# Last layer of a two-layer decoder trunk in hand-placed memory: loads moved into the recurrent stage, own columns by a register offset, an fp32r query product, and one block for the last steps

## The chip, the cores and the metric

The kernel runs on the 8 cores of one Trainium2 chip. Every core runs the same program. The first layer is computed in full by every core; of the last layer's expert step each core computes only its own 64 of the 512 tokens. The metric is the device time of the slowest core in microseconds (us), the median over runs.

## The reference, cut to what matters

```python
h = x                                              # (1, 512, 1024) float32
h = h + even_mixer(rmsnorm(h, even_norm_g), ...)   # two kinds of attention
h = h + peer_ffn(rmsnorm(h, ffn_norm_g[0]), ...)   # experts by product keys
h = h + odd_mixer(rmsnorm(h, odd_norm_g), ...)     # the recurrent layer
h = h + peer_ffn(rmsnorm(h, ffn_norm_g[1]), ...)
return rmsnorm(h, final_g)

def odd_mixer(h, ...):                             # D_RNN = 1280, ten blocks of 128 channels
    gate, xr = jnp.split(h @ w_in, 2, axis=-1)
    xr = conv4(xr) + conv_b                        # causal, per channel
    r = sigmoid(xr_block @ w_ra + b_ra); i = sigmoid(xr_block @ w_ri + b_ri)
    log_a = -8 * r * softplus(-lam); a = exp(log_a)
    u = sqrt(-expm1(2 * log_a)) * (i * xr)
    hs = scan over tokens of hs = a * hs + u
    return (gelu(gate) * hs) @ w_out

def peer_ffn(h, w_q, sub_keys, u_tab, v_tab):      # 8 heads, 128 x 128 = 16384 experts
    q = (h @ w_q).reshape(B, S, 8, 2, 128)
    s = einsum('bshcd,hckd->bshck', q, sub_keys)
    top 16 of each half, the best 16 of their 256 sums -> ids; g = softmax(best)
    act = gelu(h . u_tab[ids])                     # 128 experts of 1024 numbers for a token
    return sum over experts of (g * act) * v_tab[ids]
```

## The kernel before, in words

`build` runs the stages one after another: `even_layer`, `peer` (the experts of layer 0), `odd_layer`, `own_final`. A stage is a `Block` in which each engine (TensorE PE, VectorE DVE, ScalarE ACT, GpSimd POOL, and SP, which issues DMAs) has a queue of instructions written out by hand with semaphores. A block ends when all five queues have come to their end; only then does the next one begin. So a queue of SP that is still issuing DMAs holds all engines.

float32 products on PE are made either directly, or in three products of fp32r parts: `hi` is the operand rounded by a copy on ACT, `lo` the rest, subtracted on POOL or DVE.

The last layer goes through these blocks:

- `norm_block("odd_norm")`: RMSNorm of all 512 tokens, turned into `hi` and `lo` (channels on partitions). Its SP queue also makes the recurrent layer's first loads: `first_loads` issues three units of `w_in`, nine small vectors (four bytes an element) and the gate weights; `load_own` issues `own_block`, `own_token` and the store of h to `h_rows`.
- `odd_mix`: ten units of recurrent channels over all tokens, then five pairs of gate units for the core's own 64 tokens. For every unit ACT (`split`, L1114) and POOL (L1174) split the weights; PE makes 24 products (L1073 to L1075) and, one unit later, the two gate products (`products`, L1060); DVE copies the unit out of PSUM (L1244), convolves (L1249, L1253); ACT makes the sigmoids and tanh (`gates`), POOL the product with i (L1184); `scan` on DVE is run for units 0 to 3 beside units 6 to 9, and for the rest after them. DVE first computes `soft` and `neg` from lambda (`half_log1p`, 15 instructions on 10 columns). The core's own 64 of 512 columns are picked by eight multiply-adds with a one-hot vector `own_block`: `own_columns` (L1197, L1200; 16 instructions, 8 for hi and 8 for lo) and `own_states` (L1223, L1226; 16 instructions).
- `own_project`: its SP queue issues the rest of `w_out`, then the gain, the keys and four quarters of `w_q` (2 MB each); PE makes the output product of 10 rows of `w_out` (L1289); DVE adds it to the core's own rows (L1299).
- `own_norm`, `own_experts`: norm (L2346 to L2360) and transposes; the query product in plain float32 (L2453), its transposes, the scores; then the picks in two groups of two heads on DVE (`group`, L2518 to L2606), and the 128 gathered rows: `Gather.issue` on POOL (L1385) issues an indirect DMA of 128 rows of 4 KB into one of 14 slots (`rooms`), `Gather.use` on DVE makes a dot product (u rows, L1406) or adds a weighted row (v rows, L1414). The order is u 0 to 31, v 0 to 15, u 32 to 47, v 16 to 31, u 48 to 63, v 32 to 63. 64 tokens with eight heads lie as 128 rows with four heads each.
- `own_fold`, `own_final`: the two accumulators and the two halves of rows are added (one half moved by a DMA), the final norm, the store.

## Time and profile before

| | |
|---|---|
| median of 3 runs | 2301.03 us (2294.57 to 2302.12) |
| the profiled execution, its own time | 2295.03 us |
| its span, slowest core (core 0) | 2293.3 us |
| spans of the cores | 2255.6 to 2293.3 us |

The profile is of core 0. Times in the rows count from the start of its span. The odd layer's norm begins at about 1813 us, the recurrent stage at 1837 us, the last layer's gathers at 2067 us. "Idle before" in square brackets is the time in which the engine stood still ahead of an instruction, and what ended it; `PEq` or `POOLq` there is a block's end.

### The profile page before, as it was taken

Reading aid. Unit: us, or ns where it says so; the run is one execution under the profiler, and the core shown is the slowest. Engines: PE = TensorE matmul, PEld = TensorE weight load, DVE = VectorE, ACT = ScalarE, POOL = GpSimd, SP = SyncE. Lnnn points to the kernel's source line nnn. Section 1 sums busy time; section 2 is a strip of 40 time slices with the busy share of each in tenths; the row PEclk is TensorE's granted clock in tenths of the full one; section 3 lists DMA queues with packets and bytes.
Section 4 is the critical chain, followed back from the end, with each engine's and each line's share of the span. In section 5 each row is a group of like instructions: output and inputs, shape, how many; then the busy total and the mean of one; then the engine's idle time right before and its main releaser. Section 6 shows DMA issues by size and latency. Waiting matters only on the chain. (4 is left out here: it accounts for less than half of the span.)

```text
span 2293.3 us, 25715 instructions; the slowest of 8 cores (2255.6 to 2293.3 us)
## 1 busy us (share of the span) xinstructions
PE 1825.4 (80%) x9033; PEld 1513.1 (66%) x9033; DVE 1678.7 (73%) x2877; ACT 740.8 (32%) x1215; POOL 1203.8 (52%) x761
## 2 busy tenths in 40 slices
PE   5898998889999899969999999999999677560000
PEld 4686555779999899857777789888888655230000
DVE  3433455426999599939999999899989689428777
ACT  4133454333333344523333333333333346010000
POOL 2333533244545411047788868787777255107873
PEclk9876899889999778989999999999999899785555
DMA  4221000244434499979999999999999342528997
GB/s 113 65 67 35 1 1 20 72 149 137 137 112 124 149 300 307 294 262 322 314 319 335 329 313 324 328 329 337 335 315 339 57 141 71 184 85 278 327 325 260
DMA packets 249279, 476.36 MB, mean 208 GB/s; under 512 B 33472, under 2 KB 144576, under 8 KB 249152
## 3 DMA queue, kind: packets, MB, share of 16 engines
q1 hardware_dynamic: 193712, 272.85, 38.1%
q0 software_dynamic: 55440, 201.88, 26.7%
q8 instruction: 73, 1.20, 0.2%
q14 instruction: 54, 0.44, 0.1%
HBM read 432.34 MB, written 42.07 MB: 207 GB/s over the span
## 5 line engine op out<-in xcount | busy, mean ns | idle before, releaser
L2226 POOL TENSOR_TENSOR peer_dense_v_lo<-peer_dense_v,peer_dense_v_hi 128x1024 fp32r<-128x1024 f32 x128 | 333.5, 2606 | 223.0 <-ACT peer_dense_v_hi L2187 222.2
L2161 PE MATMUL bank<-peer_dense_v_hi,peer_dense_w_hi 128*128 128x512 f32 x768 | 309.0, 402 | 45.8 <-DVE peer_dense_w_lo L2264 39.6
L2162 PE MATMUL bank<-peer_dense_v_lo,peer_dense_w_hi 128*128 128x512 f32 x768 | 303.2, 395 | 0.0
L2163 PE MATMUL bank<-peer_dense_v_hi,peer_dense_w_lo 128*128 128x512 f32 x768 | 302.9, 394 | 0.0
L2264 DVE TENSOR_TENSOR peer_dense_w_lo<-peer_dense_w,peer_dense_w_hi 128x384 fp32r<-128x384 f32 x128 | 224.2, 1751 | 44.2 <-ACT peer_dense_w_hi L2193 42.3
L2187 ACT ACTIVATE peer_dense_v_hi<-peer_dense_v 128x1024 fp32r<-128x1024 f32 x128 | 135.9, 1062 | 323.2 <-PE bank L2163 254.1
L1385 POOL DMA_INDIRECT peer_gather_ring<-in_peer_u,peer_ids x128 | 161.8, 1264 | 130.7 <-DVE peer_gather_dots L1406 91.1
L2161 PEld LDWEIGHTS bank<-peer_dense_v_hi,peer_dense_w_hi 128*128 128x128 f32 x768 | 145.7, 190 | 103.2 <-issue 69.6
L1406 DVE CUSTOM_DVE_ANT_0 peer_gather_ring<-peer_gather_ring,peer_rows 128x1024 f32<-128x1024 f32 x128 | 187.6, 1482 | 19.9 <-DMA peer_gather_ring<-in_peer_u,peer_ids 19.9
L1414 DVE SCALAR_TENSOR_TENSOR peer_gather_acc<-peer_gather_ring,peer_gather_w,peer_gather_acc 128x1024 f32<-128x1024 f32 x126 | 186.4, 1508 | 19.3 <-DMA peer_gather_ring<-in_peer_v,peer_ids 15.8
L1585 PE MATMUL bank<-peer_hn_hi,peer_pick_w_hi 128*128 128x384 f32 (+1 forms) x496 | 178.9, 361 | 11.0 <-POOL peer_pick_w_lo L1691 6.6
L1586 PE MATMUL bank<-peer_hn_lo,peer_pick_w_hi 128*128 128x384 f32 (+1 forms) x496 | 177.6, 358 | 0.0
L1587 PE MATMUL bank<-peer_hn_hi,peer_pick_w_lo 128*128 128x384 f32 (+1 forms) x496 | 177.4, 358 | 0.0
L1385 POOL DMA_INDIRECT peer_gather_ring<-in_peer_v,peer_ids x128 | 158.2, 1236 | 28.7 <-issue 22.6
L1691 POOL TENSOR_TENSOR peer_pick_w_lo<-peer_u,peer_pick_w_hi 128x1024 fp32r<-128x1024 f32 x46 | 113.6, 2471 | 105.5 <-ACT peer_pick_w_hi L1634 105.5
L2163 PEld LDWEIGHTS bank<-peer_dense_v_hi,peer_dense_w_lo 128*128 128x128 f32 x768 | 146.0, 190 | 31.7
L2162 PEld LDWEIGHTS bank<-peer_dense_v_lo,peer_dense_w_hi 128*128 128x128 f32 x768 | 145.9, 190 | 27.4
L2150 PE MATMUL bank<-peer_hn_hi,peer_dense_u_lo 128*128 128x384 f32 x432 | 145.1, 336 | 0.0
L2148 PE MATMUL bank<-peer_hn_hi,peer_dense_u_hi 128*128 128x384 f32 x432 | 144.9, 335 | 0.0
L2149 PE MATMUL bank<-peer_hn_lo,peer_dense_u_hi 128*128 128x384 f32 x432 | 144.7, 335 | 0.0
L2193 ACT ACTIVATE peer_dense_w_hi<-peer_dense_w 128x384 fp32r<-128x384 f32 x128 | 66.0, 515 | 178.0 <-DVE peer_dense_w L2258 177.2
L516 POOL TENSOR_TENSOR proj_w_lo<-even_w_in,proj_w_hi 128x1024 fp32r<-128x1024 f32 (+1 forms) x23 | 54.6, 2378 | 101.4 <-ACT proj_w_hi L400 101.2
(446 smaller groups left out, 4559.3 us busy)
## 6 DMA issues: line engine op xcount, KB each, us to landing
peer_dense_v<-in_peer_v SPq DMA_DIRECT2D x64, 1024.0 KB
peer_dense_u<-in_peer_uT SPq DMA_DIRECT2D x27, 1024.0 KB
gate_matrix<-peer_gate_stage SPq DMA_DIRECT2D x12, 2048.0 KB
peer_dense_g<-gate_matrix SPq DMA_DIRECT2D x32, 768.0 KB
peer_u<-in_peer_uT SPq DMA_DIRECT2D x23, 1024.0 KB, 6.1
peer_gate_u<-in_peer_uT SPq DMA_DIRECT2D x14, 1024.0 KB
even_w_in<-in_even_w_in SPq DMA_DIRECT2D x22, 512.0 KB, 4.1
lru_w_in<-in_odd_w_in SPq DMA_DIRECT2D x20, 512.0 KB, 3.9
```

The costliest lines, as they stand in the source:

```text
L1385: pool.indirect_dma_start(self.ring[n % self.SLOTS], None, self.u_tab if side == "u" else self.v_tab, bass.IndirectOffsetOnAxis(ap=self.id ...
L1406: dve.tensor_tensor_reduce(row, row, self.rows[:, k // self.picks, :], 1.0, 0.0, ALU.mult, ALU.add, self.dots[:, k:k + 1]) \
L1414: dve.scalar_tensor_tensor(acc[:], row, w, acc[:], ALU.mult, ALU.add).then_inc(self.used, 1)
L1585: pe.matmul(o, wh, hi[:, k, tokens], start=(k == 0), stop=False)
L1586: pe.matmul(o, wh, lo[:, k, tokens], start=False, stop=False)
L1587: last = pe.matmul(o, wl, hi[:, k, tokens], start=False, stop=(k == KD - 1))
L2150: last = pe.matmul(o, ul, hi[:, k, tokens], start=False, stop=(k == KD - 1))
L2161: pe.matmul(o[:], wh, vh, start=(x == 0), stop=False)
L2162: pe.matmul(o[:], wh, vl, start=False, stop=False)
L2163: last = pe.matmul(o[:], wl, vh, start=False, stop=(x == NK - 1))
L2226: pool.tensor_tensor(v_lo[:, x % 2], v[:, x // 2 % 2, x % 2], v_hi[:, x % 2].bitcast(F32), ALU.subtract).then_inc(S["v_lo"], 1)
L2264: dve.tensor_tensor(w_lo[:, x % 2], w[:, x % 2], w_hi[:, x % 2].bitcast(F32), ALU.subtract).then_inc(S["w_lo"], 1)
```

## The change

The last layer is laid out by hand in memory (`placed`, `Region`, `OddMap`), so that a tile can lie where another one has been used up, and the blocks `own_project`, `own_norm`, `own_experts`, `own_fold` and the two of `own_final` become one, `own_layer`.

- The nine small loads of the recurrent layer are issued from SP in `even_project`, at unit 4; the vectors `soft` and `neg` are computed at the end of that block. `own_block` is gone.
- In `odd_mix` ACT copies the unit out of PSUM and makes the first tap (`first_tap`); DVE makes the other three. The own columns are taken by copies with a register offset `mine` (two for hi and lo, one for each part of the states).
- SP loads `w_out` in three parts (4, 3 and 3 rows, 2, 1.5 and 1.5 MB) and quarter 0 of `w_q` between the recurrent layer's own weights, and the keys and quarter 1 at the end. The first eight rows' product is made in `odd_mix`.
- `own_layer` loads quarters 2 and 3. The query product is made of fp32r parts: the stationary operand holds the 64 tokens' hi and lo side by side, the weights are split by ACT (hi, 16 pieces) and by DVE (lo of quarters 0 and 2) and POOL (lo of quarters 1 and 3). A product with two stacked identities (`ones`) turns the query and adds its two halves.
- The picks go head by head: groups 0 and 1 ahead of the gathers, groups 2 and 3 between uses 10 and 26. There are 28 slots. Gathers wait for all four query products, since their slots lie on the weights.
- The residual is added by the first v row of `Gather.use` (in both layers); the halves of rows are added after a copy on DVE; the square root's table is loaded ahead.

```diff
@@ even_project @@
                 W.load_unit(sp, n)
+                if n == W.SLOTS + 1:
+                    c.load_recurrent(sp, c.A)
...
+            decay_constants()
@@ odd_mix @@
-            sp.dma_start(w_first[:], w_first_dram).then_inc(w_first_loaded, 16)
+                if n == W.SLOTS + 1:
+                    sp.wait_ge(c.h_stored, 16)
+                    O.load_rows(sp, 0)
+                if n == W.SLOTS + 3:
+                    O.load_rows(sp, 1)
+                if n == NR + WS + 2:
+                    sp.wait_ge(S["unit"], NR)
+                    sp.wait_ge(S["own_hi"], 2)
+                    O.load_rows(sp, 2)
+                    O.load_q(sp, 0)
+            sp.wait_ge(S["product"], 2 * NR)
+            O.load_keys(sp)
+            sp.wait_ge(S["w_hi"], W.UNITS)
+            sp.wait_ge(S["w_lo"], W.UNITS)
+            O.load_q(sp, 1)
...
+            pe.wait_ge(S["ri"], 2 * NR - 2)
+            pe.wait_ge(S["yT"], 1)
+            O.project(c, pe, yT, 0, TURN)
...
+            def first_tap(n):
+                x, yn = xr[:, n % 2], y[:, n % 2, :]
+                act.wait_ge(S["unit"], n + 1)
...
+                act.activation(x[:, CONV_W - 1:], c.ps[n % UB][:], ACT.Copy).then_inc(S["xr"], 1)
+                act.wait_ge(S["xr"], n + 1)
...
+                act.activation(yn, x[:, 0:SEQ], ACT.Identity, scale=c.cw[:, 0, n:n + 1], bias=c.cb[:, n:n + 1]) \
+                    .then_inc(S["tap"], 1)
...
             for n in range(NR + 1):
+                if n < NR:
+                    first_tap(n)
                 split(n + WS)
...
+            mine = dve.value_load(c.own_token[0:1, 0:1], min_val=0, max_val=SEQ - OWN)
+            for own, x in ((own_hi, hi), (own_lo, lo)):
+                dve.tensor_copy(own[:], x[:, :, bass.ds(mine, OWN)].bitcast(F32)).then_inc(S["own_hi"], 1)
...
+            for n in range(4, TURN):
+                scan(n)
+            gated(0, 0, TURN)
+            for n in range(TURN, NR):
+                scan(n)
+            gated(1, TURN, NR)
@@ own_layer, TensorE @@
+            O.project(c, pe, yT, 8, NR).then_inc(S["summed"], 1)
...
+            product(0)
+            product(1)
...
+            turn(0)
+            turn(1)
+            scores(0)
+            scores(1)
+            product(2)
+            product(3)
@@ own_layer, GpSimd @@
+            for j in range(PIECES):
+                split_lo(pool, 1, j, S["lo_p"])
+            pool.wait_ge(S["normed"], 1)
...
+            for j in range(PIECES):
+                split_lo(pool, 3, j, S["lo_p"])
+            pool.wait_ge(S["q"], 4)
...
+                G.issue(pool, n)
@@ own_layer, VectorE @@
+            for j in range(EARLY):
+                split_lo(dve, 0, j, S["lo_v"])
+            dve.wait_ge(c.own_landed, 16)
+            dve.wait_ge(S["summed"], 1)
...
+            for g in range(2):
                 group(g)
...
             for n in range(G.N):
+                if n in (THIRD_AT, FOURTH_AT):
+                    g = 2 if n == THIRD_AT else 3
+                    group(g)
...
                 G.use(dve, n)
...
+            dve.tensor_tensor(acc[0][:], acc[0][:], acc[1][:], ALU.add).then_inc(last, 1)
+            dve.wait_ge(last, 1)
+            dve.tensor_copy(other[own], acc[0][OWN:P, :]).then_inc(last, 1)
+            dve.wait_ge(last, 2)
+            dve.tensor_tensor(acc[0][own], acc[0][own], other[own], ALU.add).then_inc(last, 1)
```

## Rows read from the trace of the kernel before

**Rows 1.** The page's head and its part 1.

```profile
span 2293.3 us, 25715 instructions; the slowest of 8 cores (2255.6 to 2293.3 us)
...
PE 1825.4 (80%) x9033; PEld 1513.1 (66%) x9033; DVE 1678.7 (73%) x2877; ACT 740.8 (32%) x1215; POOL 1203.8 (52%) x761
```

**Rows 2.** Windows: stretch, length, busy us (instructions) by engine, PEclk, DMA share, GB/s.

```profile
1892.00:1926.00 34.00, 32.36 (x122) 22.43 (x123) 30.88 (x31) 22.29 (x32) 17.81 (x8) 1.00 0.21 62
...
1996.00:2008.00 12.00, 0.00 (x0) 0.00 (x0) 0.68 (x2) 0.00 (x0) 0.00 (x0) 0.64 1.02 356
...
2102.00:2140.00 38.00, 0.00 (x0) 0.00 (x0) 27.07 (x39) 0.22 (x1) 30.07 (x27) 0.50 0.97 314
```

**Rows 3.** Timeline of SP's queue in the last layer: start us, us.

```profile
1815.75 1.20 SPq L981 DMA_DIRECT2D lru_lam<-in_odd_lam  x1
...
1836.14 0.43 SPq L77 DMA_DIRECT2D h_rows<-h  x1
...
1979.12 28.53 SPq L2655 DMA_DIRECT2D own_w_q<-in_peer_w_q  x4
```

**Rows 4.** Timeline of DVE, from the norm to the own rows' sum.

```profile
1822.23 6.15 DVE L192 SCALAR_TENSOR_TENSOR odd_hn_lo<-bank,odd_norm_gT,odd_hn_hi 128x512 fp32r<-128x512 f32 x8 [2.76 <-ACT odd_hn_hi L166]
1837.05 0.06 DVE L1228 MEMSET lru_xr<- 128x6 f32 x1 [8.67 <-PEq L123]
...
1843.14 2.31 DVE L216 TENSOR_TENSOR lru_q<-lru_z 128x10 f32<-128x10 f32 x1
...
1995.39 1.29 DVE L1299 TENSOR_TENSOR own<-bank,own 128x512 f32<-128x512 f32 x2 [20.30 <-PE bank L1289]
```

**Rows 5.** Timeline of PE in the recurrent stage, the output product and the query product.

```profile
1840.62 0.77 PE L1073 MATMUL bank<-odd_hn_hi,lru_w_hi 128*128 128x512 f32 x1 [14.19 <-ACT lru_w_hi L1114]
...
1899.69 1.02 PE L1060 MATMUL bank<-lru_y,lru_wa 128*128 128x512 f32 x2
...
1907.01 1.02 PE L1060 MATMUL bank<-lru_y,lru_wa 128*128 128x512 f32 x2
...
1923.47 1.13 PE L1060 MATMUL bank<-lru_y,lru_wa 128*128 128x512 f32 x2 [0.88 <-DVE lru_y L1253]
...
1981.16 14.13 PE L1289 MATMUL bank<-odd_w_rest,odd_yT 128*128 128x512 f32 x32 [0.36 <-DMA odd_w_rest<-in_odd_w_out]
...
2040.83 7.08 PE L2453 MATMUL bank<-own_w_q,own_hnT 128*64 128x512 f32 x16
```

**Rows 6.** Timeline of POOL: the last splits, and the gathers' issues.

```profile
1941.03 14.37 POOL L1174 TENSOR_TENSOR lru_w_lo<-lru_w_in,lru_w_hi 128x1024 fp32r<-128x1024 f32 x5
...
2066.87 1.00 POOL L1385 DMA_INDIRECT h<-in_peer_u,own_ids  x1 [49.77 <-DVE own_ids L2599]
...
2088.73 1.99 POOL L1385 DMA_INDIRECT h<-in_peer_u,own_ids  x1 [0.30 <-issue]
```

**Rows 7.** Groups of instructions from 1700 us on: busy us, mean ns, idle before.

```profile
L1174 POOL TENSOR_TENSOR lru_w_lo<-lru_w_in,lru_w_hi 128x1024 fp32r<-128x1024 f32 x20 | 52.9, 2654 | 71.1 <-ACT lru_w_hi L1114 71.1
...
L1414 DVE SCALAR_TENSOR_TENSOR own_gather_acc<-odd_w_rest,own_gather_w,own_gather_acc 128x1024 f32<-128x1024 f32 x36 | 46.0, 1286 | 8.1 <-DMA odd_w_rest<-in_peer_v,own_ids 7.3 <-DVE own_gather_w L1401 0.8
...
L1114 ACT ACTIVATE lru_w_hi<-lru_w_in 128x1024 fp32r<-128x1024 f32 x20 | 21.0, 1054 | 46.3 <-PE bank L1075 27.4 <-PEq L123 9.6 <-DMA lru_w_in<-in_odd_w_in 5.3
```

**Rows 8.** Timeline of DVE, the first group of picks: its first instruction and its ids.

```profile
2052.46 0.88 DVE L2518 MAX8 own_picks_top_v<-own_picks_sc 128x8 f32<-128x128 f32 x4 [37.81 <-ACT own_picks_sc L2497]
...
2066.42 0.18 DVE L2599 CAST own_ids<-own_picks_idf 128x32 uint32<-128x32 f32 x1
```

**Rows 9.** Timeline of DVE and SP at the end.

```profile
2274.60 2.52 DVE L1414 SCALAR_TENSOR_TENSOR own_gather_acc<-h,own_gather_w,own_gather_acc 128x1024 f32<-128x1024 f32 x2
...
2289.56 0.54 SPq L2691 DMA_DIRECT2D out_own<-final_o  x1
```

**Rows 10.** Timelines of SP and DVE in the first layer's projection.

```profile
29.81 17.71 SPq L265 DMA_DIRECT2D even_w_in<-in_even_w_in  x4
...
206.68 2.80 DVE L495 SCALAR_TENSOR_TENSOR even_Kn_lo<-bank,even_Kn_hi 64x512 fp32r<-64x512 f32 x4 [3.50 <-ACT even_Kn_hi L423]
```

923 lines of the change are left out of this document (462 added, 461 removed).

## The prediction, made before the changed kernel was timed

> **What bounds the kernel now.** I read the head of the page and its busy shares first [rows 1]: no engine is busy through the span, so the shares say little, and the layer that the change touches has to be read by stage. The windows give that [rows 2]: beside units 6 to 9 of the recurrent stage TensorE is busy 32.4 of 34 us at the full clock, so that stretch is its own work; from 1996 to 2008 every engine stands still while the DMA engines move 356 GB/s; from 2102 to 2140 the DMA engines are 97% busy at 314 GB/s, so the gathers are bound by transfer. The timelines of the single engines then show what ends each wait. The chain that ended last holds only the last instructions of the page, so I follow the waits by hand.
>
> Four places are waits and not work. (1) The norm's last instruction on DVE ends at 1822.23 + 6.15 = 1828.38, and DVE's next starts at 1837.05 after 8.67 us at a block's end [rows 4]. In between only SP works: its small loads are issued from 1815.75 to 1836.57 [rows 3]. (2) The recurrent stage's tail: the last unit's product is done at 1923.47 - 0.88 = 1922.59 [rows 5], the own rows' sum starts at 1995.39 [rows 4], 72.8 us later. (3) The sum ends at 1996.7, but SP is issuing the query weights from 1979.12 to 2007.65 [rows 3] and holds the block. (4) The query product takes 7.1 us a quarter [rows 5], all four come before the picks, whose first group of two heads takes 2066.60 - 2052.46 = 14.1 us to its ids [rows 8]; the first gather is issued at 2066.87 [rows 6]. From there the gathers take 210.2 us, to 2277.12, and the end 16.2 us, to 2293.3 [rows 1, 9].
>
> **The change part by part.** All terms are against the profiled execution (span 2293.3, own time 2295.03; the median, 2301.03, lies 6.0 above it).
>
> *First layer.* The nine vectors take some 12 us of issue on SP, now after load 4 of the projection. There four loads are spread over 17.7 us [rows 10], about 6 us apart, with three buffers of lead; one gap hides 6 us, the lead the rest. I take 0; with the lead gone it is 6. At that block's end 15 DVE instructions on 10 columns follow the last one, which ends at 209.5 [rows 10]. An instruction of this size took 0.18 us when POOL was only issuing [rows 8] and 2.31 beside POOL's subtraction [rows 4]. POOL has nothing left to subtract there: 15 x 0.2 = **+3** (bound above: two held once each, +7). In the expert step of layer 0 one of two additions of 128x1024 goes; nothing lies beside it but PE's last products: **-1**, between 0 and -1.3 (the nearest row of this size is 1.29 [rows 7]).
>
> *Norm to recurrent stage.* SP's queue now needs two or three small rows fewer than 10 us after 1815.75, so DVE's end at 1828.38 decides, plus the 0.4 us of a block's end: start at 1828.8 instead of 1837.05, **-8.3**.
>
> *Ten units.* Before, 1837.05 to 1922.59: 85.5 us. Two starts of the product with wa, one unit apart, lie 7.32 us apart (1899.69, 1907.01 [rows 5]): 5.6 for the unit, 1.7 for its gate products, PE without a gap. In the first units DVE was the slower one, with 16 column picks beside the convolution, and the lambda chain stood ahead of them. After: 3.6 us from the stage's start to the first product, as before (1837.05 to 1840.62), 10 x 7.32 less one pair of gate products (1.7), and 4 us: 3 for products at the lower clock at first, 1 for ACT, which now has the first tap behind its two batches of exponentials. 3.6 + 73.2 - 1.7 + 4 = 79.1: **-6.4**. Bounds: without the 4 it is -10.4; if POOL holds DVE's taps for 2.31 us in each of six units beyond PE's slack, +7.5.
>
> *Last unit to the own rows' sum* (before 72.8). Counted from the last unit's end. SP issues unit 16's weights at +6, then 1.5 MB of w_out and 2 MB of w_q, then unit 17: 4.5 MB at 356 GB/s [rows 2] is 12.6 us, so unit 17 lands at +19. What was hidden (1 MB after the last unit) is now ahead of three splits. ACT splits 17, makes the last roots (2.4), splits 18 and 19: +25.5. POOL's subtractions take 2.65 each [rows 7], the last ends at +29.5; before, five of them took 14.37 in a row and ended at 1955.4, +32.8 [rows 6]. Last pair, gelu, transposes: 5 us, +34.5. DVE has left off the 16 own_states instructions and is done before. Then 16 of the 20 output products, 14.13/16 = 0.88 each [rows 5]: 14.1, +48.6, block's end +49. In the new block the sum waits for four more products (3.5), and for three of DVE's lo pieces, which wait for ACT's table load and pieces of 1.05 [rows 7]: +7.3. Sum at +56.3: **-16.5**. Bounds: 11 us less if the big loads cost nothing and the output product is covered by the last splits; 6 more if ACT and POOL fall behind once more.
>
> *Own rows' sum to first gather* (before 71.5, of which 12.7 are (3)). Sum, squares, root, Newton steps, scaling: 5.5 us of DVE, but POOL subtracts four pieces (2.65 each) beside it, and a DVE instruction can wait for a whole one (2.31 us for 10 columns [rows 4]); I take half of 10.6: 10.5 together. The Trainium skill (SBUF — State Buffer, Who interferes with whom) states that the port pair of VectorE and GpSimd is an exclusive lock held for a whole instruction, also when VectorE reads two SBUF inputs and GpSimd reads. The row agrees. If each of the four pieces held DVE in full, it would be 5.3 us more, and the forecast 2239. Transposes, the hi part on ACT, the lo part on DVE: 4.5. Two quarters of 16 products of 512 columns at 5.6/24 = 0.23 us: 7.4, and 2 for PE after standing still: 9.4. Copy, turn, place, scores: 3.8. A group of one head: the small instructions stay, the large halve: 8.5 of 14.1, and 3 beside POOL's last quarter: 11.5. Sum 39.7: **-31.8**. The other branch, quarter 3 (POOL's pieces, then the product, for which the gathers wait), ends within about 3 us of it. Bounds: -40 with no contention at all, -22 with all of it.
>
> *Gathers.* 128 transfers of 0.52 MB at 314 GB/s [rows 2] are 214 us; the stage takes 210.2. DVE's 64 dot products and 64 additions of 1.29 [rows 7] with two groups among them stay below that. More slots change little where the engines are 97% busy: **-1** (-5 to +6).
>
> *End.* 16.2 before. Two additions, the copy, squares, root, Newton steps, scaling: 7.3; store and rest 4.0 as before (2289.3 to 2293.3 [rows 1, 9]): 11.3, **-4.9**. Two block ends, one DMA and one table load go.
>
> Sum: 3 - 1 - 8.3 - 6.4 - 16.5 - 31.8 - 1 - 4.9 = -66.9. 2301.0 - 66.9 = **2234**.
>
> **The rivals.** *Little contention* (0.15): the 4 us in the ten units, the 5 and 3 us beside POOL and 5 us of the late loads don't come: 17 us less, 2217. For it: 0.18 us against 2.31 shows that most of a small instruction's time is waiting; against it: POOL has more to do than before. *Everything gets in the way* (0.2): POOL's subtractions hold DVE's taps in the units (+14) and the norm (+5), 2253. For it: the chain on 10 columns was held by just this. *The other side* (0.03): POOL's issue becomes the bound of the gathers. At 2088.73 an issue takes 1.99 + 0.30 us [rows 6], one of eight such while DVE makes dot products without a gap. 128 x 2.29 = 293 instead of 210, +83: 2317. It decides from a mean spacing of (210.2 + 66.9) / 128 = 2.16 us; now it is 1.64. For it: the picks between uses 10 and 26 leave DVE behind, so dot products run without gaps for longer. Against it: as soon as POOL is slower than DVE, DVE stands still and issues are quick again. The same section of the Trainium skill states that a VectorE instruction with two SBUF inputs doesn't hold a GpSimd instruction that only writes; by it the 1.99 would not be DVE's doing and this rival falls, while the trace shows the long issues just in DVE's gapless stretch. *The change doesn't do what it says* (0.02): the loads under the recurrent stage keep so much from its own weights that only the place of the wait changes. 16 MB would have to move at a third of the rate; within 0.3% of before.
>
> **How the numbers follow.** My forecast has 0.6, its own range is 2222 to 2246. The two neighbours lie at 2217 and 2253; with the bounds of the terms beyond them, 2213 to 2257 leaves out some 2 in 10. What this measurement can tell from no change is about 0.3%, 7 us. Only the third and fourth rival reach 2294: faster 0.95, same 0.02, slower 0.03.
>
> **What the profile after would show.** The stage after the norm starts 8 us sooner, with no idle time at a block's end there; PE without gaps from unit 1 on, starts of wa products 7.3 us apart; a wait of ACT for w_in behind the two large loads near unit 17; the own rows' sum 55 to 58 us after the last unit; the first gather 38 to 42 us after that; the gathers again at 310 to 330 GB/s; 11 us after the last use. Wrong I would be if the units' spacing is above 8 us, if the first gather waits for quarter 3 by more than 5 us, or if the gathers' spacing changes.

## The result and the profile after

The changed kernel took 2277.7 us (median of 6 runs, 2262.47 to 2366.57) where the kernel before took 2302.12 beside it; the ratio is 0.9847, 95% interval 0.9817 to 0.9878. Ratios leave out the executions in which one half of the chip ran at a lower clock; the medians hold them, and the profiles of two edited kernels below, `late_loads` (cores 4 and 5 above all) and `picks_alone` (cores 4 to 7), come from such executions. The forecast was 2234.0, range 2213 to 2257: the sign is right, the time outside the range. Timed twice more, each time on chip 5, the ratio was 0.9771 (0.9705 to 0.9836) and 0.9855 (0.9813 to 0.9897). So the change gives some 1.5 to 2.3%, 35 to 53 us, and not 67.

The head of the changed kernel's page. Its slowest core is core 3, whereas it was core 0 before [rows 1]; core 0 ends at 2246.5.

```profile
span 2260.8 us, 25761 instructions; the slowest of 8 cores (2218.1 to 2260.8 us)
...
PE 1788.7 (79%) x9049; PEld 1495.6 (66%) x9049; DVE 1654.6 (73%) x2866; ACT 770.1 (34%) x1264; POOL 1198.4 (53%) x772
```

One core of one execution proved a poor ruler, so I took the same points from the timelines of all eight cores in three profiles of each kernel. Means in us; the forecast is the term of its sum:

| stretch | before | after | moved by | forecast |
|---|---|---|---|---|
| start to layer 0's attention | 202.0 | 204.8 | +2.7 | +3 |
| to the last norm's start | 1601.7 | 1605.0 | +3.3 | -1 |
| to the recurrent stage | 21.2 | 15.3 | -5.8 | -8.3 |
| to the own rows' sum | 158.8 | 141.7 | -17.1 | -22.9 |
| to the first gather | 67.9 | 41.4 | -26.5 | -31.8 |
| to the last use | 212.3 | 218.1 | +5.8 | -1 |
| to the end | 16.4 | 11.6 | -4.8 | -4.9 |
| all | 2280.3 | 2237.9 | -42.3 | -66.9 |

The metric takes the slowest core. It lies 16 us above the mean of the cores before (2293.3, 2299.0 and 2296.7) and 19 us above it after (2260.8, 2261.5 and 2249.6), and after the change it is core 3 each time. So the slowest core moved by 39 us in the mean of the three profiles.

**Norm.** Timelines of SP and DVE on core 0, answering to [rows 3, 4]. SP is through at 1829.3; the DVE instruction that ends the norm is followed by the next block 0.34 us after it, where 8.67 us lay before.

```profile
1827.21 2.07 SPq L96 DMA_DIRECT2D h_rows<-h  x1
```
```profile
1828.69 5.85 DVE L211 SCALAR_TENSOR_TENSOR odd_hn_lo<-bank,odd_norm_gT,odd_hn_hi 128x512 fp32r<-128x512 f32 x8 [2.76 <-ACT odd_hn_hi L185]
1834.88 0.06 DVE L1348 MEMSET lru_xr<- 128x6 f32 x1 [0.34 <-PEq L142]
...
1848.39 4.35 DVE L1359 SCALAR_TENSOR_TENSOR lru_y<-lru_xr,lru_cw,lru_y 128x512 f32<-128x512 f32 x3 [9.56 <-ACT lru_y L1262]
...
1953.65 1.22 DVE L1345 TENSOR_TENSOR odd_yT<-bank,lru_s 128x1024 f32<-128x1024 f32 x1
...
1976.59 1.28 DVE L2710 TENSOR_TENSOR own<-bank,own 128x512 f32<-128x512 f32 x2
```

**Units and tail.** Timeline of PE on core 0, answering to [rows 5]. Most products with wa lie 7.2 to 7.3 us apart as forecast (1860.13, 1867.39), but two gaps are 10.2 and 8.7 us, behind ACT's batches of exponentials, so PE does not run without gaps, as the forecast had it. The product that follows the tenth unit comes at 1915.86, so the units took 80.5 us from 1834.88 (forecast 79.1). From there to the sum it is 61.2 us (forecast 56.3). The output product starts at 1956.44, 41.0 after the last unit, where I had 34.5.

```profile
1860.13 1.02 PE L1178 MATMUL bank<-lru_y,lru_wa 128*128 128x512 f32 x2
...
1867.39 1.12 PE L1178 MATMUL bank<-lru_y,lru_wa 128*128 128x512 f32 x2
...
1915.86 1.13 PE L1178 MATMUL bank<-lru_y,lru_wa 128*128 128x512 f32 x2 [0.42 <-DVE lru_y L1359]
...
1956.44 7.13 PE L1099 MATMUL bank<-h,odd_yT 128*128 128x512 f32 x16
...
1970.74 3.67 PE L1099 MATMUL bank<-odd_w_last,odd_yT 128*128 128x512 f32 x8 [0.30 <-PEq L1130]
```

What came late is seen on POOL, ACT and SP of the same core: POOL waits 6.91 us for a split of ACT, which is busy with its batch of exponentials and the first taps; therefore SP, which waits for POOL, issues the big loads only at 1925.45 (+10.0 after the last unit, forecast +6), and ACT then stands 6.37 us for the weights behind them (until +26.7, forecast +19).

```profile
1922.16 2.75 POOL L1306 TENSOR_TENSOR lru_w_lo<-lru_w_in,lru_w_hi 128x1024 fp32r<-128x1024 f32 x1 [6.91 <-ACT lru_w_hi L1234]
...
1946.70 5.28 POOL L1306 TENSOR_TENSOR lru_w_lo<-lru_w_in,lru_w_hi 128x1024 fp32r<-128x1024 f32 x2 [0.28 <-ACT lru_w_hi L1234]
```
```profile
1942.16 1.06 ACT L1234 ACTIVATE lru_w_hi<-lru_w_in 128x1024 fp32r<-128x1024 f32 x1 [6.37 <-DMA lru_w_in<-in_odd_w_in]
```
```profile
1925.45 0.53 SPq L1079 DMA_DIRECT2D odd_w_last<-in_odd_w_out  x1
1926.03 0.48 SPq L1083 DMA_DIRECT2D own_w_q<-in_peer_w_q  x1
```

**Sum to first gather.** DVE on core 0: instructions on one column take 1.56 and 2.26 us beside POOL's subtractions (the reciprocal ahead of them, in a gap of POOL's, 0.16).

```profile
1980.94 0.16 DVE L2695 RECIPROCAL own_a_r<-own_a_std 128x1 f32<-128x1 f32 x1 [0.27 <-ACT own_a_std L2541]
1981.13 1.56 DVE L2697 TENSOR_TENSOR own_a_r<-own_a_r 128x1 f32<-128x1 f32 x1
1982.72 2.26 DVE L2699 SCALAR_TENSOR_TENSOR own_a_r<-own_a_r,own_a_ms 128x1 f32<-128x1 f32 x1
1985.02 2.26 DVE L2701 SCALAR_TENSOR_TENSOR own_a_r<-own_a_r,own_a_r 128x1 f32<-128x1 f32 x1
1987.32 1.28 DVE L2719 SCALAR_TENSOR_TENSOR own_b_hn<-own,own_a_r,own_gain 128x1024 f32<-128x1024 f32 x1
```

The first gather follows at 2018.82, released by the ids and by nothing of the last two quarters (answering to [rows 6]):

```profile
2018.82 1.00 POOL L1425 DMA_INDIRECT own_room_a<-in_peer_u,own_a_ids  x1 [6.34 <-DVE own_a_ids L2684]
```

**Gathers.** While the transfers run they run as before: 328 GB/s from 2060 to 2098 on core 0 at a DMA share of 0.99 [rows 2]. But on core 3 DVE's third group of picks, which starts at 2041.6 between uses 9 and 10, took 35.7 us, where it takes 9.1 on cores 0, 2, 4, 5, 6 and 7. Its timeline shows no long instruction, only idle time between small ones. The first 18 instructions, up to 2044.7, run without a pause, though three of them wait for the one before; from there on idle time lies ahead of nearly every instruction that waits for the one before it:

```profile
2050.33 0.28 DVE L2643 MAX8 own_d_best<-own_e_cand 128x8 f32<-128x112 f32 x1 [5.62 <-remote]
...
2054.37 0.28 DVE L2647 MAX8 own_d_best<-own_e_rest 128x8 f32<-128x112 f32 x1 [2.00 <-issue]
...
2063.83 0.42 DVE L2654 TENSOR_SCALAR own_d_sh<-own_d_best_i 128x16 uint32<-128x16 uint32 x1 [4.66 <-remote]
...
2066.01 0.17 DVE L2657 TENSOR_SCALAR own_d_shf<-own_d_sh 128x16 f32<-128x16 uint32 x1 [1.75 <-remote]
...
2068.19 0.17 DVE L2661 TENSOR_TENSOR own_d_ab<-own_d_shf 128x16 f16<-128x16 f32 x1 [1.93 <-remote]
...
2071.22 0.17 DVE L2665 SCALAR_TENSOR_TENSOR own_d_ab<-own_d_shf,own_d_best_i 128x16 f16<-128x16 f32 x1 [2.76 <-remote]
```

ACT is late too: its conversion at 2047.11, for which it needs DVE's indices, comes 2.6 us after the last of them was written, so this is not a matter of DVE alone. POOL then runs out of free buffers and stands 11.06 us, and later 12.25; at the end DVE works off what has landed, with the DMA engines nearly still. Timeline of ACT, of POOL, and the windows of the last 20 us (columns as in [rows 2]), all on core 3:

```profile
2039.08 0.38 ACT L2524 ACTIVATE own_c_sc<-bank 128x256 f32<-128x256 f32 x1 [9.10 <-remote]
2047.11 0.23 ACT L2529 ACTIVATE own_a_top_f<-own_a_top_i 128x32 f16<-128x32 uint32 x1 [7.65 <-remote]
```
```profile
2078.93 1.68 POOL L1425 DMA_INDIRECT own_room_a<-in_peer_v,own_a_ids  x1 [11.06 <-DVE own_a_dots L1446]
...
2110.93 1.68 POOL L1425 DMA_INDIRECT own_room_c<-in_peer_u,own_a_ids  x1 [12.25 <-DVE own_a_dots L1446]
```
```profile
2229.00:2249.00 20.00, 0.00 (x0) 0.00 (x0) 19.96 (x18) 0.00 (x0) 0.00 (x0) 0.50 0.07 26
```

**End.** 11.6 us, answering to [rows 9]: the last use ends at 2234.9 on core 0, SP issues the store at 2241.97, the core ends at 2246.5.

### The profile page after: what moved, and what is told of

It reads as the page before. It is cut to its first block and busy times, and to the rows that moved or that the text cites. A ratio compares the mean times of both kernels' runs of the same rounds, so it can differ in the third digit from the quotient of the medians.

```text
span 2260.8 us, 25761 instructions; the slowest of 8 cores (2218.1 to 2260.8 us)
## 1 busy us (share of the span) xinstructions
PE 1788.7 (79%) x9049; PEld 1495.6 (66%) x9049; DVE 1654.6 (73%) x2866; ACT 770.1 (34%) x1264; POOL 1198.4 (53%) x772
## 3 DMA queue, kind: packets, MB, share of 16 engines
q1 hardware_dynamic: 193456, 272.58, 39.4%
## 5 line engine op out<-in xcount | busy, mean ns | idle before, releaser
L1425 POOL DMA_INDIRECT peer_gather_ring<-in_peer_u,peer_ids x128 | 154.7, 1209 | 133.3 <-DVE peer_gather_dots L1446 96.9
L1458 DVE SCALAR_TENSOR_TENSOR peer_gather_acc<-peer_gather_ring,peer_gather_w,peer_gather_acc 128x1024 f32<-128x1024 f32 x126 | 199.3, 1606 | 25.4 <-DMA peer_gather_ring<-in_peer_v,peer_ids 23.6
L1446 DVE CUSTOM_DVE_ANT_0 peer_gather_ring<-peer_gather_ring,peer_rows 128x1024 f32<-128x1024 f32 x128 | 176.7, 1393 | 27.5 <-DMA peer_gather_ring<-in_peer_u,peer_ids 26.5
L1425 POOL DMA_INDIRECT peer_gather_ring<-in_peer_v,peer_ids x128 | 160.3, 1252 | 26.7 <-issue 22.0
L2207 PEld LDWEIGHTS bank<-peer_dense_v_hi,peer_dense_w_lo 128*128 128x128 f32 x768 | 145.7, 190 | 31.8
L1629 PEld LDWEIGHTS bank<-peer_hn_hi,peer_pick_w_hi 128*128 128x128 f32 x496 | 94.2, 190 | 17.2 <-issue 7.6
```

What stands on the lines that cost most here:

```text
L1425: pool.indirect_dma_start(self.ring[n % self.SLOTS], None, self.u_tab if side == "u" else self.v_tab, bass.IndirectOffsetOnAxis(ap=self.id ...
L1446: dve.tensor_tensor_reduce(row, row, self.rows[:, k // self.picks, :], 1.0, 0.0, ALU.mult, ALU.add, self.dots[:, k:k + 1]) \
L1458: dve.scalar_tensor_tensor(acc[:], row, w, acc[:], ALU.mult, ALU.add).then_inc(self.used, 1)
L1629: pe.matmul(o, wh, hi[:, k, tokens], start=(k == 0), stop=False)
L2207: last = pe.matmul(o[:], wl, vh, start=False, stop=(x == NK - 1))
```

## The experiments

Theory A: the forecast's missing 25 us are layer 0's spread, the late loads behind ACT's taps, POOL's subtractions in DVE's way, and small dependent instructions that stall while gathers are in flight. In short, a *stall* below is idle time of an engine ahead of an instruction whose inputs are ready. The rivals: the change itself makes layer 0 longer (theory B in the expectations); more gathers in flight crowd the stage; two cores are slow by themselves. All lengths below are means of the eight cores of one profile unless a core is named.

### The two kernels again: how far is one execution from another?

No edit. Before, second and third profile:

> The unchanged kernel of before, profiled a second time: it leaves nothing out. It asks how far one execution's landmarks stand from another's, above all where layer 0 ends. In the first profiles the last norm starts at 1799.2 us (mean of the cores) before and at 1811.3 after. Theory A (the 12 us are the spread of layer 0's expert step, whose transfers run at 310 to 328 GB/s with the DMA engines 94 to 99% busy, and no effect of the change): here the norm starts anywhere from 1795 to 1812, and the changed kernel's second profile falls in the same span. Theory B (they are the change's, by its addresses or its one addition less): here 1799 within 3, and the changed kernel again 1811 within 3. The gather stage (first issue to last use, 211.3 before): 211 within 4 on both theories.

> The kernel of before, a third profile, on one chip with the next three. Theory A (layer 0's length is spread): from the attention's start to the last norm anything from 1596 to 1611 us (mean of the cores), as before 1596 and 1608. Theory B (the changed kernel is longer there by its own doing): 1596 to 1602, and the changed kernel beside it 1606 to 1611.

After, second and third profile:

> The changed kernel unchanged, profiled a second time and timed in five rounds. Theory A on the last norm's start (spread of layer 0): anywhere from 1795 to 1812; theory B (the change's): 1811 within 3. For the gathers: in the first profile cores 1 and 3 took 33.2 and 35.7 us for the third group of picks, where the other six took 9.1, with 1.2 to 5.6 us idle ahead of each small instruction that waits for the one before it. If that belongs to these cores whenever gathers run, two or so cores show it again and the gather stage is 216 to 220 in the mean; if it was an accident of that execution, every group takes 9 to 10 and the stage is 211 to 214. Ratio to the kernel before 0.982 to 0.988.

> The changed kernel, a third profile, timed beside the two combined ones. Theory A: attention's start to last norm 1598 to 1611, theory B: 1606 to 1611 and at least 5 more than the kernel of before on this chip. Cores 1 and 3 stall in their third group again, 25 us and more; the stage of the gathers 216 to 219, cores 1 and 3 some 10 above the rest; ratio to before 0.978 to 0.986.

Measured, from the attention's start to the last norm: before 1595.8, 1607.8, 1601.4; after 1606.6, 1607.6, 1600.8. On one chip in one batch the third profiles have 1601.4 and 1600.8. The second pair, also of one batch, has 1607.8 and 1607.6. The 12 us of the first pair (1799.2 and 1811.3 at the norm) were mostly spread of the expert step; theory B falls. The attention's start moved by 1.3, 3.6 and 3.3 us in the three pairs, 2.7 in the mean, as forecast. The ratio of the second pair's batch, 0.9771, lies below the 0.982 to 0.988 that was expected; that of the third, 0.9855, lies inside. The stall is no accident: the third group on cores 1 and 3 takes 33.2 and 35.7, 34.4 and 24.7, 41.2 and 26.7 us. Their gather stage is 227.1 in the mean of the three profiles, that of the other six cores 215.1; before it is 210.7 and 212.9. Also before, the second group, which runs beside the first 14 gathers, takes 14.8 to 18.5 us on cores 1 and 3 and 14.7 or 14.8 elsewhere: the trace of before showed the stall, in small.

### Fewer gathers in flight; the groups first; the groups alone

```diff
+    rooms = rooms[:14]
```

> The changed kernel with 14 buffers for the gathers in place of 28, as before the change. Theory A (more gathers in flight than before make each wait between small dependent instructions long, and crowd the start of the stage): the stalls in groups 2 and 3 go, and the stage falls from about 218 to 211 to 214, the kernel 4 to 7 us faster than the changed one. Rival (the stalls come from gathers running at all, and the deeper ring is the cover that lets the transfers go on beneath the picks): the same stalls, less cover, the DMA engines idle while the groups run, and the stage grows to 225 to 235 on the cores that stall, the kernel 0 to 10 us slower than the changed one.

Measured: third group 15.3 and 21.1 us on cores 1 and 3, stage 217.8. Ratio to before 0.9763 (0.9671 to 0.9855), against 0.9771 for the changed kernel in that batch. Neither theory holds as it stands: the stalls are shorter and not gone, and the stage is neither 211 to 214 nor 225 and more. Fewer gathers in flight shorten the stall, and the thinner cover seems to give it back: the DMA share of core 3 falls to 0.81 from 40 to 80 us after its first gather (changed kernel: 0.99).

```diff
-    THIRD_AT, FOURTH_AT = 10, 26
+    THIRD_AT, FOURTH_AT = 0, 0
```

> The changed kernel with the third and fourth group of picks ahead of the first dot product, in place of between uses 10 and 26; POOL still issues the first gather as soon as the first group's ids are there, and ACT does the fourth group's two small functions ahead of the first gelu. Theory A (small dependent instructions stall only once the gathers have run for some 10 us): the groups come sooner and mostly escape; the cores that stalled gain 10 to 15 us of the stage, the others nothing, the kernel 3 to 8 us faster. Rival (they stall from the first gather on): the same 33 us a group on the same cores, now with all 28 buffers filled and POOL standing: stage 5 to 20 us longer on these cores. If no core stalls in any of these runs, all four kernels' stages are within 3 us of each other.

Measured: third group 19.9, 29.8, 20.2 and 30.5 us on cores 0 to 3, stage 220.1, ratio 0.9765 (0.9704 to 0.9825). The rival is right: there is no shelter right behind the first gathers, and two more cores stall (the fourth group, too, takes 15.3 and 14.6 us on cores 0 and 2).

```diff
+            pool.wait_ge(S["ids"], GROUPS)
             for n in range(G.N):
```

(with the groups first, as above)

> The changed kernel with all four groups of picks ahead of the first dot product, and POOL issues no gather before the fourth group's ids are there. Theory A (DVE's small dependent instructions stall because gathers are in flight, on some cores): every group takes 9.1 us (the first 12.7) on all eight cores, also on cores 1 and 3; the first gather comes 27 to 28 us later (68 to 70 us after the sum), and the stage from first gather to last use shrinks to 207 to 212 in the mean, cores 1 and 3 no longer than the others. So the kernel is about 20 us slower, and the stage's 6 us over the kernel before are the picks'. Rival (cores 1 and 3 are slow by themselves, with or without gathers): they take 25 to 35 us for their third group here too. Rival for the stage (it is 218 long for another reason, as the final gain's load or the ring's order): 215 to 220.

Measured: groups 2 to 4 take 9.1 us on all cores, 1 and 3 too; first gather 70.3 after the sum; ratio 0.9887 (0.983 to 0.9944). Core 3 of this kernel, timeline of DVE, the instructions that stalled above (one line further down in this file):

```profile
2024.91 0.17 DVE L2655 TENSOR_SCALAR own_d_sh<-own_d_best_i 128x16 uint32<-128x16 uint32 x1
...
2025.19 0.18 DVE L2658 TENSOR_SCALAR own_d_shf<-own_d_sh 128x16 f32<-128x16 uint32 x1
...
2025.48 0.18 DVE L2662 TENSOR_TENSOR own_d_ab<-own_d_shf 128x16 f16<-128x16 f32 x1
```

So the groups stall only when gathers are in flight; the cores by themselves do not do it. The stage missed its forecast of 207 to 212 in the mean (220.4): 211 to 217 us on six cores, core 3 with 212.5 among them, but 234.7 and 243.9 on cores 0 and 1. There DVE stood still later, without any group of picks, so a stall is not bound to the picks; the waits of core 1 in that stage:

```profile
DVE own_room_a L1446 <- issue: 23.1, 17, 3.0
DVE own_d_acc L1458 <- remote: 15.5, 1, 15.5
...
DVE own_a_dots L1446 <- issue: 8.1, 13, 1.3
```

The last of these lines tells something of the cause. It is the reading of the accumulator, the second half of each dot product (one `tensor_tensor_reduce` in the program), and the program has no wait ahead of it. On cores 2 and 4 to 7 no such reading was held in any of the 18 profiles; on core 1 here 13 were, for 8.1 us. So late semaphores alone don't make the stall.

### The groups later

```diff
-    THIRD_AT, FOURTH_AT = 10, 26
+    rooms = rooms[:20]
+    THIRD_AT, FOURTH_AT = 26, 58
```

> The changed kernel with the third and fourth group of picks ahead of uses 26 and 58 in place of 10 and 26, and 20 gather buffers, so that the ids are still there in time. In the changed kernel the third group, which starts 23 us after the first gather, takes 25 to 37 us on two cores, the fourth, 77 us after it, only 12 to 13. Theory A (the stall belongs to the first 50 to 60 us, in which POOL fills all buffers): both groups take 9 to 14 everywhere, the stage of cores 1 and 3 falls from 223 to 230 to 213 to 218, the mean from 218 to 214 to 216. Rival (it strikes the first group behind the gathers' start, whenever it comes): the third group again 20 us and more on these cores, their stage 220 and more.

Measured: core 1: 17.3 us for the third group, stage 216.6; core 3: 25.2 and 19.0, stage 224.9; stage 216.9 in the mean; ratio 0.9826 (0.9796 to 0.9855). Both groups were expected at 9 to 14 us on every core; core 1's third, 17.3, is shorter than in the changed kernel (33 to 41), core 3's, 25.2, is not (25 to 36), and the fourth group now takes 14.7 and 18.5 us on cores 0 and 2 as well. The mean of the stage is 1 us below the changed kernel's.

### The late loads and the first tap

```diff
-                if n == NR + WS + 2:
...
+            sp.wait_ge(S["unit"], NR)
+            sp.wait_ge(S["own_hi"], 2)
+            O.load_rows(sp, 2)
+            O.load_q(sp, 0)
             sp.wait_ge(S["product"], 2 * NR)
```

> The changed kernel, but SP issues the last three rows of w_out and the first quarter of the query weights behind the last of the twenty w_in loads, in place of ahead of unit 17's. In the changed kernel ACT waits 6.4 us for unit 17's weights, which land 26.8 us after the last unit ends (forecast: 19), and POOL's last subtraction ends at +36.6 (forecast: 29.5). Theory A (the scans are next): ACT's wait goes, POOL ends at +30, but DVE's chain of scans, which ends with the first part of yT at +39.5 without a gap, hardly moves; the own rows' sum comes 2 to 4 us sooner (mean of the stage after its start 141.9 now, then 138 to 140). Rival (the splits alone set the end): 6 to 7 us sooner, 135 to 136. Rival of the other side (the late loads are now missed by the output product or the first quarter's splits): 142 or more.

Measured: stage's start to the sum 140.8 (changed kernel 141.7). On core 0 POOL's last subtraction ends at 1935.81, 30.2 after the last unit (36.6 in the changed kernel), as both theories had it, and ACT's wait for w_in in the tail is 2.50 us instead of 6.37. But the output product starts at 1944.08, 38.5 after the last unit (41.0), because it needs yT, whose first part DVE's chain of scans ends at 38.4 after the last unit (39.4 in the changed kernel). And a part of these 2.5 us is lost again: TensorE, which had stood 2.23 us, made the first 16 products in 9.99 us in place of 7.13, at a granted clock of 0.50, the lower of its two levels (1.2 of 2.4 GHz), where the changed kernel has 1.00. Timelines of DVE and PE and the window behind the product's start, all on core 0:

```profile
1942.76 1.23 DVE L1344 TENSOR_TENSOR odd_yT<-bank,lru_s 128x1024 f32<-128x1024 f32 x1
```
```profile
1944.08 9.99 PE L1099 MATMUL bank<-h,odd_yT 128*128 128x512 f32 x16 [2.23 <-issue]
```
```profile
1944.00:1949.00 5.00, 4.92 (x6) 2.19 (x7) 4.72 (x6) 0.00 (x0) 0.00 (x0) 0.50 1.02 368
```

Cores 3 and 5 do the same after 2.95 and 2.97 us of standing; core 2 stood 2.98 and kept 1.00. In the mean of the cores the product starts 2 us sooner (119.6 after the stage's start instead of 121.5) and the sum 1 us, on cores 0 to 3 alone 3 and 1.6, where 2 to 4 were expected for the sum. 1 us is also no more than the changed kernel's own profiles and cores leave open (141.3 to 141.9 by profile, 137.6 to 144.6 by core). So a transfer that was late by 8 us was worth 2 or 3 at the product's start and less at the sum: the next chain lay close behind it. The ratio, 0.9707 (0.9635 to 0.9778), was taken without the changed kernel on that chip, so it says little of this edit; the same holds for the ratios of `picks_alone` above and of the next kernel.

```diff
@@ odd_mix, ScalarE @@
-                if n < NR:
-                    first_tap(n)
@@ odd_mix, VectorE @@
-                dve.wait_ge(S["tap"], n + 1)
+                dve.wait_ge(S["unit"], n + 1)
...
+                dve.tensor_copy(x[:, CONV_W - 1:], c.ps[n % UB][:]).then_inc(S["xr"], 1)
...
+                dve.tensor_scalar(yn, x[:, 0:SEQ], c.cw[:, 0, n:n + 1], c.cb[:, n:n + 1], ALU.mult,
+                                  ALU.add).then_inc(S["tap"], 1)
```

> The changed kernel with the copy of a unit out of PSUM and the first tap of the convolution on DVE again, as before the change, in place of ACT. In the changed kernel the starts of the wa products lie 7.3 us apart, but 10.2 at ACT's first batch of exponentials and 9.0 at its second; the tenth unit's comes 89.4 us after the stage's start. Theory A (ACT's batches delay the taps): with the taps on DVE these two gaps shrink to 7.5 to 9, but DVE, held by POOL's subtractions (4.3 us for three taps that take 2.3 alone), now needs 7 to 8.5 us a unit, with scans up to 11: tenth wa product at 88 to 92, sum within 2 us of 141.9. Rival 1 (ACT is the cause and DVE has room): 3 to 5 us sooner. Rival 2 (DVE is full, moving the tap was worth it): 5 to 10 us later.

Measured: 137.4 instead of 141.7, the first rival. On core 0 products with wa come 7.2 to 7.7 us apart through the seventh, without the gap of 10.2 us; later gaps are 8.3, 9.1 and 10.6, so the tenth comes hardly earlier (89.7 instead of 90.6), but ACT's splits do: SP issues the big loads 84.6 us after the stage's start on core 0, where the changed kernel has 90.6. The move of the copy and of one tap to ACT, a part of the change, costs 4 us of this stretch. Ratio 0.9799 (0.9717 to 0.9881).

### The query product in plain fp32

```diff
-                    pe.matmul(o, hnT[:, k, :], O.w_hi[:, i, k, :], start=(k == 0), stop=False)
-                    last = pe.matmul(o, hnT[:, k, :], O.w_lo[i][:, k, :], start=False, stop=(k == KD - 1))
+                    last = pe.matmul(c.ps[Q_BANK[i]][:], hnT[:, k, :], O.w[i][:, k, :], start=(k == 0), stop=(k == KD - 1))
```

(and no splits of the weights or of the rows)

> The changed kernel with the query product in plain fp32 again: eight matmuls a quarter on the loaded weights in place of sixteen on their hi and lo parts, no splitting on ACT, POOL or DVE, and both halves of the transposed rows hold the same values. Block, loads and picks stay. 7.1 us a quarter in place of 3.7. Theory A (the splits cost about what the faster product gives, by DVE's small instructions held at 1.56 to 2.26 us beside POOL's subtractions, group 0 at 12.7 in place of 9.1, and the lo pieces ahead of the sum): from the start of the recurrent stage to the sum 2 us less, the norm 5 us less, two quarters 7 more, the first group 3.5 less; first gather then waits for the fourth quarter: 39 to 43 us after the sum, where the changed kernel has 41.4, and the kernel within 0.3% of the changed one. Rival (the split product is worth what it looks): 7 us for the first two quarters and 7 for the other two, 48 to 55 us from sum to first gather, 10 us slower.

Measured: stage's start to the sum 139.6 (141.7), sum to first gather 42.4 (41.4), 182.0 together in place of 183.1: the split product is worth nothing here. There is no ratio for this kernel, so this rests on its one profile. DVE on core 2 of this kernel, the norm's small steps:

```profile
1943.33 1.29 DVE L2685 TENSOR_TENSOR own<-bank,own 128x512 f32<-128x512 f32 x2 [14.75 <-PE bank L1099]
...
1946.54 0.16 DVE L2674 TENSOR_TENSOR own_a_r<-own_a_r 128x1 f32<-128x1 f32 x1
1946.73 0.16 DVE L2676 SCALAR_TENSOR_TENSOR own_a_r<-own_a_r,own_a_ms 128x1 f32<-128x1 f32 x1
1946.93 0.16 DVE L2678 SCALAR_TENSOR_TENSOR own_a_r<-own_a_r,own_a_r 128x1 f32<-128x1 f32 x1
1947.13 1.28 DVE L2694 SCALAR_TENSOR_TENSOR own_b_hn<-own,own_a_r,own_gain 128x1024 f32<-128x1024 f32 x1
```

From the sum to the scaling it is 3.8 us, in the changed kernel 10.7: seven us, most of them behind POOL. By the Trainium skill (SBUF — State Buffer, Who interferes with whom) VectorE and GpSimd share a port pair under an exclusive lock held for an instruction; this pair of traces agrees, with 0.16 against 1.56 to 2.26 us. The first group of picks takes 9.1 instead of 12.7. Both together pay for the slower product. The gather waits here for the fourth quarter, which the next edit removes, since the first 16 buffers don't lie on the weights any more:

```diff
-            pool.wait_ge(S["q"], 4)
             for n in range(G.N):
+                if n == 16:
+                    pool.wait_ge(S["q"], 4)
```

> The plain fp32 query product of before on the changed kernel, as in the run ahead of this, and the gathers' first 16 buffers are issued without a wait for the fourth quarter's product: these lie where the hi parts of the weights stood, which this kernel does not have. There the first group's ids were ready 9.1 us after its start, and the gather came 5.8 us behind them. Theory A: sum to first gather 36 to 37.5 us in place of 42.4 (changed kernel: 41.4), the stage unchanged (216 to 219), the kernel 5 to 8 us faster than the changed one. Rival (the gathers' transfers slow the last two quarters or the second group, or the stage is bound by what the third group waits for): the first gather at 37, and the stage 4 to 6 us longer, so nothing gained.

Measured: sum to first gather 39.2, on core 4 37.0, stage 216.2, ratio 0.9795 (0.9764 to 0.9826). TensorE's granted clock was lower in this batch's profiles (0.80 from 1860 to 1900 on a core of the kernel with the later groups, where the changed kernel has 0.93 at the same point), and lengths in which PE sets the pace are some us longer in it (stage's start to the sum: 146.2 here, 147.2 with the later groups). Of the 5.8 us that the gather had waited, 3.3 are gained; 36 to 37.5 was expected.

### The vectors in the norm again

```diff
         def loads(sp):
-            W.first_loads(sp)
+            W.load_unit(sp, 0)
+            W.load_unit(sp, 1)
+            c.load_vectors(sp, A)
+            W.load_unit(sp, 2)
+            W.load_gates(sp)
             c.store_rows(sp)
```

> The changed kernel, with the eight small vectors (all but lam) loaded on SP in the norm of layer 1 again, between unit 1's and unit 2's weights, as before the change; lam and its constants stay in the first layer. Theory A (SP's issues of these vectors, some 14 us in its queue, were what held the norm's block open): from the norm's start to the recurrent stage 15.4 becomes 18 to 23 (before: 18.4 to 23.7 by core, mean 20.9 and 21.6), the kernel 3 to 8 us slower than the changed one. Rival (something else shortened it, as one addition less or the moved lambda chain): it stays at 15 to 16. For the first layer: the attention starts at 202.5 to 204 in place of 204.7 if the loads cost it something, else unchanged.

Measured: norm to recurrent stage 18.8, by core 16.1 to 21.5, where the changed kernel has 15.0 to 15.7 on every core. Ratio 0.9866 (0.9831 to 0.9901). SP's queue of small loads is the cause, as the prediction had it, for 3.5 of the 5.8 us. This edit does not bring back the loads of `own_block` and lambda, whose issues took 4.83 and 1.20 us of SP's queue on core 0 of the kernel before; they may be the rest, but no run has them.

### Everything together

The combined kernel has the taps on DVE, the late loads, the fp32 product with free first buffers, 20 buffers with the groups ahead of uses 26 and 58, and the final gain's load behind use 112:

```diff
             sp.wait_ge(S["sc"], GROUPS)
+            sp.wait_ge(G.used, 112)
```

> All that the runs point to in one kernel: taps on DVE (4.5 us less up to the sum), the late loads behind the last w_in load (1), the plain fp32 query product with the free first 16 buffers (2 up to the sum, 5 up to the first gather), the groups at uses 26 and 58 with 20 buffers (2 to 4 of the stage), and the final norm's gain, 0.5 MB, loaded behind use 112, where the DMA engines are half idle, in place of among the first gathers (1.6). If they add up: recurrent stage's start to the sum 134 to 136 (changed kernel 141.9), sum to first gather 36 to 38 (41.4), stage 211 to 214 (218), so 14 to 19 us faster than the changed kernel, 0.3% or more faster than each of the single ones. Rival (the transfers are the bound, and an earlier start is given back in the stage): the first two as said, the stage 218 or more, 8 to 12 us faster.

> The combined kernel again, in one batch with the changed one. If its parts reach the end: start of the recurrent stage to the end 416 to 420 in the mean of the cores (changed kernel 428), 0.3 to 0.6% faster than the changed kernel. Rival (given back in the gathers, whose transfers bound all cores): the end within 4 us of the changed kernel's.

The kernel `combined_early` has 28 buffers and uses 10 and 26 again:

> The combined kernel with 28 buffers and the third and fourth group ahead of uses 10 and 26 again, as in the changed kernel. Against the combined one it shows what the groups' place is worth: theory A (the stall on two cores delays their end): these cores' gather stage 223 to 230 in place of 213 to 221, the mean 2 to 4 us longer, the kernel 0 to 5 us slower than the combined one. Rival (the place doesn't matter, since the buffers cover most of it): the same within 1 us in the mean.

| kernel | ratio to before (95%) | stage's start to sum | sum to gather | gather stage | norm's start to end |
|---|---|---|---|---|---|
| after, in this batch | 0.9855 (0.9813 to 0.9897) | 141.3 | 41.3 | 219.0 | 428.4 |
| combined, first | 0.9802 (0.9783 to 0.9822) | 140.2 | 38.4 | 215.6 | 421.1 |
| combined, again | 0.9769 (0.9727 to 0.9812) | 135.2 | 37.0 | 215.5 | 414.6 |
| combined, groups early | 0.9785 (0.9748 to 0.9823) | 135.4 | 37.2 | 223.6 | 422.9 |

(The 428 us in the expectations count from the norm's start and not, as they say, from the recurrent stage's.) From the norm on the combined kernel is 14 us faster than the changed one beside it, and its first profile, from another batch, 7. Late groups with 20 buffers against early ones with 28 are worth 8 us of the stage: 216.5 and 213.8 on cores 1 and 3 (219.0 and 221.6 in the first profile) against 246.1 and 232.9. The late place does not remove the stalls (the fourth group takes 21.5 and 21.1 us on these cores, and in the first profile the third takes 27.8 on core 3), but they cost less of the stage there. Nor must a stall strike in a group. On core 1 of `combined_early` the third group takes 9.1 us; it only starts 58.5 us after the first gather, because ACT, which has to hand it its scores, stands 24.03 us ahead of one copy, whose inputs PE had finished at 1999.4, and 23.36 ahead of the next. Timelines of PE, ACT and DVE on that core:

```profile
1997.44 1.96 PE L2442 MATMUL bank<-ident,own_c_q 128*128 128x64 f32 x16
```
```profile
2027.23 0.39 ACT L2503 ACTIVATE h<-bank 128x256 f32<-128x256 f32 x1 [24.03 <-issue]
2050.98 0.38 ACT L2509 ACTIVATE own_c_sc<-bank 128x256 f32<-128x256 f32 x1 [23.36 <-remote]
```
```profile
2051.39 0.49 DVE L2585 MAX8 own_d_top_v<-own_c_sc 128x8 f32<-128x128 f32 x2 [22.64 <-issue]
```

In the time of the slowest core the gain is less clear: the intervals of the combined kernels and of the changed one, 0.9727 to 0.9812 and 0.9813 to 0.9897, just meet, and which core ends last is decided as much by where layer 0 leaves it; in the second profile of the combined kernel core 1 began its norm at 1855.7, 37 us after the mean. The mean of all cores' spans is 2233.7 in that profile and 2233.7 in the changed kernel's third: what the last layer gained, layer 0, in which the two do not differ, had lost by its spread.

## Why the prediction missed

The time lies outside the range because the gain was forecast 24.6 us too large, in the mean of the cores. By the forecast's own steps:

- **First layer, +3**: right (+2.7). The addition less in the expert step, -1: drowned in a spread of 12 us between executions.
- **Norm to recurrent stage, -8.3**: on core 0 right to 0.2 us (15.5 forecast, 15.2 measured), and SP was the cause. But core 0 before had 23.7 us there, the mean core 21.2. I had taken the baseline from the slowest core, which is slowest partly because it waited longest in just the places that the change mends. Where every core ends at the same new length, the gain is the mean's: -5.8. The same in the next gap but one: 71.5 us from sum to gather on core 0, 67.9 in the mean, 3.6 of the 5.3 missing there.
- **Ten units, -6.4**: right in size (80.5 against 79.1), partly by luck. PE needs 7.3 us a unit, as forecast. But of the 4 us on top, 3 stood for the lower clock at first, where the first two units took about 1 us more than the others, and 1 for ACT, behind whose batches two gaps were 2.9 and 1.4 us too long. DVE's three taps took 4.35 us beside POOL, but PE covered it.
- **Last unit to the sum, -16.5**: failed. 61.2 us in place of 56.3. I had SP's big loads at +6 and ACT's splits as steady; ACT's taps behind its exponentials held POOL, POOL held SP, and all came 4 to 8 us late. The taps back on DVE won 4.3; the loads alone 1, since DVE's scans end close behind and TensorE then made its product at the lower clock on three cores.
- **Sum to first gather, -31.8**: 41.4 in place of 39.7, right in size but for the baseline. That the split product was worth its splits, I never asked; the run says it is not.
- **Gathers, -1**: failed, and the largest miss: +5.8 measured. Transfers were priced well (328 GB/s), POOL's issue was no bound (1.24 + 0.30 us in the mean on core 0, where 2.16 would have decided), but I took DVE's two groups beside the gathers at their length without gathers. On cores 1 and 3 the third takes 25 to 41 us instead of 9.1, their stage is 16 us longer, and core 3 becomes the last one, 14.3 us behind core 0. Of the 2.2 us on the other cores 1.6 may be the final gain, 0.52 MB at 318 GB/s, which the prediction left out of the stage's bytes (67.7 MB in place of 67.1); this is worked out and no run takes it alone.
- **End, -4.9**: right (-4.8).

The last layer's gain was therefore forecast too large by the baseline (2.5 us at the norm, and 3.6 of the 5.3 up to the first gather), by the tail (5.8) and by the gathers (6.8); layer 0's spread holds another 4.3.

Of the rivals, *everything gets in the way* had the right sign of the error, but its two places (taps, norm) had been priced about right by the forecast. *Little contention* had the wrong sign, and *the change doesn't do what it says* falls with the stretches above. The rival of POOL's issues falls too: on core 0, 33 of the 128 issues took over 1.5 us and 85 took 0.94 to 1.3, in a stage in which DVE's work is nearly all dot products and additions. By the Trainium skill (SBUF — State Buffer, Who interferes with whom) a VectorE instruction with two SBUF inputs doesn't hold a GpSimd one that only writes. If an issue is such an instruction, the larger part agrees; a quarter does not, as all 33 long issues began beside a dot product or an addition and none beside a smaller instruction. What made these long no run shows.

Not settled: what makes the stalls, 1 to 10 us long between small instructions and up to 24 us on ACT. They need gathers in flight (picks alone: none in the groups), are shorter with 14 of them than with 28, strike mostly cores 1 and 3, and hit ACT as well as DVE. Late delivery of semaphores can't be all of it, since DVE was also held ahead of accumulator readings that wait for none (8.1 us on core 1 of `picks_alone`). A late supply of instructions would fit that, but no run here tests it. So the step that failed is known, DVE's groups at their length without gathers, and the cause beneath it stays open.

## What to carry to other kernels

Take the baseline of each term from the mean of all cores, and two profiles, before costing a wait that a change removes; the slowest core overstates it. A chain of small dependent instructions that is moved beside saturated transfers has to be priced from rows beside such transfers, on every core (here 14.7 against 18.5 us stood in the trace of before). And a faster product that must be paid with splits on engines that hold each other up should be run against the plain one before it is kept.

## What the runs showed of the hardware

- While gathers were in flight, idle time of 1 to 10 us lay ahead of small instructions on cores 1 and 3 (now and then 0 and 2), and next to none on cores 4 to 7: in the changed kernel, with 28 buffers, 9.1 us became 25 to 41 for the same 40 or so instructions, with 14 buffers 15 and 21. It also struck dot products and accumulator readings (`picks_alone`, cores 0 and 1), and ACT for 24 us at once (`combined_early`, core 1).
- Instructions of 0.16 us on one column took up to 2.26 beside POOL's subtraction of 128x1024, 14 times as long.
- The stretch from layer 0's attention to the last norm, with the DMA engines 94 to 99% busy from 1100 to 1737 us on core 0 before, took 1596 to 1608 us (mean of the cores) in six profiles of two kernels that differ there by one addition of 128x1024.
- On cores 0, 3 and 5 of `late_loads` TensorE, after standing 2.2 to 3.0 us, made 16 products in 9.6 to 10.0 us, at a granted clock of 0.50 (the lower level) in the first 5 us. The other cores took 7.1 us; core 2 among them had stood as long (2.98 us) and kept 1.00.
